# Products of gate and up, and sums of the intermediate's quarters, on VectorE in place of GpSimd

## The chip, the cores and the metric

The kernel runs on one core of one Trainium2 chip. The metric is the device time of one execution in microseconds (us), as the median of several runs; lower is better. A core has TensorE (PE in the rows, PEld for its weight loads), VectorE (DVE), ScalarE (ACT), GpSimd (POOL) and SyncE (SP), which issues the DMAs here. Each engine works through its own program in order, and they meet at semaphores only.

## The reference

One decoder layer on 512 tokens of width 2048, in float32: a norm, one input projection, two groups of attention heads, an output projection with a residual, then a norm and a SwiGLU feed-forward part with a residual, and a final norm. The change lies in the feed-forward part (`D_FF` is 5632):

```python
    x = x + jnp.concatenate([o_a, o_b], axis=-1) @ w_out[layer]
    h = rms_norm(x, norm_ffn[layer])
    x = x + (jax.nn.silu(h @ w_gate[layer]) * (h @ w_up[layer])) @ w_down[layer]
return rms_norm(x, norm_final)
```

## The kernel before

Every large matrix product is made in split precision. An operand is split into a high part, written by ScalarE, and a low part (the operand minus its high part), written by VectorE; TensorE multiplies low by high, high by low and high by high into one sum.

The feed-forward part goes over 11 blocks of 512 columns. A block has two **groups**: an even `n` makes the gate, the odd `n` after it the up projection (`n` is 0 to 21; `block` is `n // 2`). Each group computes its 512x512 output by a scheme of seven products of quarter size in place of eight (Winograd's form of Strassen's). The weights of a group are 1024x256 quadrants `A11`, `A21`, `A12`, `A22`; VectorE makes four sums of them (`w_up_sum`, 128x2048 each, called `w_sum1` to `w_sum4` by their semaphores), and every product takes its weights as two **pieces** of 128x1024, so a group has 14 pieces. For piece `k` of group `n`, ScalarE writes the high part (`piece_hi_of`, line 1288), VectorE the low part (`piece_lo_of`, line 1881), and TensorE then runs 24 matmuls of 128x256 on it (`product`, lines 2628, 2631 and 2633). The pieces lie in a ring of four (`W_RING`): ScalarE writes piece `p` once TensorE is through with piece `p - 4`.

The products are summed in PSUM and on VectorE: `u_and_v` (lines 1958 and 1963) at step 11 of the group, `c22` (line 1969) at step 13, and in the group after it `c12` (line 1974) at step 1 and `c21` (line 1979) at step 3. In a gate group they write the quarters of the block's intermediate `quarters`, and ScalarE puts SiLU on them; in an up group they write one shared buffer `up_stage`, and each must be multiplied into its quarter before the next may overwrite it. The first quarter (0,0) is multiplied by VectorE straight from PSUM (`h11`, line 1986). The three others were multiplied by **GpSimd** (`up_times_gate`, line 1028).

The intermediate goes to DRAM as seven operands of the later down projection: the quarters (0,0), (1,1), (1,0) and four sums of quarters. GpSimd made the sums too (`h_add`, line 1034), in place. For each of the seven, `j` from 0 to 6, ScalarE writes the high part into a stage of two slots (`h_hi_of`, line 1409), VectorE the low part (`h_lo_of`, line 1999), and SyncE stores both (line 891). ScalarE may fill a slot again only when the store from it two operands ago has landed (`h_saved`). `j` = 0 runs in the up group, `j` = 1 to 6 in the gate group of the next block; that is why the group with an even `n` after a block carries the extra work. The last block keeps its intermediate on the chip and needs the three products but no sums.

The order on each engine is written out by hand. On VectorE it is the loop `for n in range(1, DOWN0): for k in range(14)`, on ScalarE the same loop with

```python
                    if not up:
                        if k in (0, 2, 3, 4, 5, 7):
                            h_hi_of(ended, (0, 2, 3, 4, 5, 7).index(k) + 1)
```

after the piece of the same `k`. Further on ScalarE, step 5 begins with `copy_p1`, a copy out of PSUM (line 1415) for which TensorE waits before piece 4 (`p1_copied`). TensorE waits for `piece_lo_done` before each piece. The names in the rows: `w_all` is the ring of pieces, `raw` and part of `proj_q` the weight slots, `proj_q` also the quarters and sums, `late` the stage, `h_scratch` its place in DRAM.

Of the kernel before, what the change touches and what calls it, by code (L numbers as in the profile page):

```python
# [10 lines left out]
ALU = mybir.AluOpType  # L11
# [304 lines left out]
def build(nc, x, rel_bias, norm_mix, norm_ffn, w_in, b_in, cmp_pos_k, cmp_pos_v, cmp_k_w1,  # L316
# [7 lines left out]
    with ExitStack() as ctx:  # L324
# [679 lines left out]
        def _(pool):  # L1004
# [18 lines left out]
            def up_times_gate(block, made, f, t):  # L1023

                n = 2 * block + 1
                pool.wait_ge(made, n)
                pool.wait_ge(gate_silu, 4 * block + 4)
                nc.gpsimd.tensor_tensor(quarter(f, t), up_stage, quarter(f, t), ALU.mult)\  # L1028
                  .then_inc(h_made, 1)

            def h_add(block, k, dst, a, b, op):
                if block or k:
                    pool.wait_ge(h_sum, 4 * block + k)
                nc.gpsimd.tensor_tensor(quarter(*dst), quarter(*a), quarter(*b), op)\
                  .then_inc(h_sum, 1)

            for block in range(FF_BLOCKS):
                up_times_gate(block, c22_made, 1, 1)
                up_times_gate(block, c12_made, 0, 1)
                if block < LAST_BLOCK:  # L1040
                    pool.wait_ge(h_made, 3 * block + 2)
                    pool.wait_ge(h11_made, block + 1)
                    pool.wait_ge(h_lo_done, 7 * block + 2)
                    h_add(block, 0, (1, 1), (0, 1), (1, 1), ALU.add)
                    h_add(block, 1, (0, 1), (0, 0), (0, 1), ALU.subtract)
                    h_add(block, 2, (0, 0), (1, 1), (0, 0), ALU.subtract)
                up_times_gate(block, c21_made, 1, 0)
                if block < LAST_BLOCK:
                    pool.wait_ge(h_made, 3 * block + 3)
                    pool.wait_ge(h_lo_done, 7 * block + 6)  # L1050
                    h_add(block, 3, (1, 0), (1, 0), (0, 0), ALU.subtract)

# [428 lines left out]
        def _(dve):  # L1481
# [506 lines left out]

            def h_lo_of(block, j):
# [90 lines left out]
            for n in range(1, DOWN0):  # L2080
                block, up = divmod(n, 2)
                for k in range(14):
                    if k == 1 and n > 1:
                        if not up:
                            h_lo_of(block - 1, 1)
                        c12(n - 1)
                    if k == 3 and n > 1:
                        c21(n - 1)
# [8 lines left out]
                    if k == 13:  # L2097
                        c22(n)
# [668 lines left out]
```

## Time and profile before

| | |
|---|---|
| median of 3 runs | 2089.18 us (2087.47 to 2089.28) |
| profiled execution, its own time | 2084.46 us |
| its span, first to last instruction | 2082.7 us |
| granted TensorE clock, mean | 0.992 of full |
| busy: PE, DVE, ACT, POOL | 2031.4, 1562.6, 957.6, 201.6 us |
| groups `n` = 1 to 21 | 840.26 to 1649.04 us of the span |

The profile is of one execution, 4.7 us below the median of the runs. Each row of a timeline has the start of an instruction and its duration in us, and in brackets how long the engine stood idle before it and for whom. Matmuls overlap: each lasts about 0.28 us and the next starts 0.11 us later, so small gaps show in the starts and not in the busy time. Starts on VectorE lie up to 0.08 us before the end of the instruction ahead.

### The profile page before, as it was taken

Reading aid. Unit: us, or ns where it says so; the run is one execution under the profiler, and the core shown is the slowest. Engines: PE = TensorE matmul, PEld = TensorE weight load, DVE = VectorE, ACT = ScalarE, POOL = GpSimd, SP = SyncE. Lnnn points to the kernel's source line nnn. Section 1 sums busy time; section 2 is a strip of 40 time slices with the busy share of each in tenths; the row PEclk is TensorE's granted clock in tenths of the full one; section 3 lists DMA queues with packets and bytes.
Section 4 is the critical chain, followed back from the end, with each engine's and each line's share of the span. In section 5 each row is a group of like instructions: output and inputs, shape, how many; then the busy total and the mean of one; then the engine's idle time right before and its main releaser. Section 6 shows DMA issues by size and latency. Waiting matters only on the chain.

```text
span 2082.7 us, 32146 instructions
## 1 busy us (share of the span) xinstructions
PE 2031.4 (98%) x13205; PEld 1808.6 (87%) x13205; DVE 1562.6 (75%) x2154; ACT 957.6 (46%) x1476; POOL 201.6 (10%) x105
## 2 busy tenths in 40 slices
PE   8999999999979999999999999999999999999998
PEld 6888777776658889999999999999999988888886
DVE  6823567768752227888889889889889898988895
ACT  5212357667652227544444444444444433333343
POOL 4000000000000000213203203203203100000002
PEclk9999999999999999999999999999999999999999
DMA  7681212222035334345345345345345864664622
GB/s 264 215 213 60 62 56 62 66 62 56 6 130 193 121 101 142 102 144 199 129 154 192 128 161 191 123 152 193 128 157 181 303 216 170 240 208 177 242 102 82
DMA packets 197779, 306.46 MB, mean 147 GB/s; under 512 B 8640, under 2 KB 121344, under 8 KB 192512
## 3 DMA queue, kind: packets, MB, share of 16 engines
q1 hardware_dynamic: 197600, 304.38, 43.9%
q8 instruction: 105, 1.72, 0.3%
q14 instruction: 42, 0.34, 0.1%
q10 hardware_dynamic: 32, 0.01, 0.0%
HBM read 248.79 MB, written 55.57 MB: 146 GB/s over the span
## 4 chain that ended last, share of the span: by engine, by line
PE 94%; DVE 2%; issue 2%; ACT 2%; DMA 0%; POOL 0%; DVEq 0%; ACTq 0%; POOLq 0%
PE bank L2628 13%; PE bank L2633 12%; PE bank L2631 12%; PE bank L2685 6%; PE bank L2683 6%; PE bank L2680 6%; PE bank L2232 3%; PE bank L2234 3%; PE bank L2233 3%; PE bank L2495 3%; PE bank L2499 3%; PE bank L2497 3%; PE bank L2398 3%; PE bank L2517 2%; PE bank L2521 2%; PE bank L2519 2%
## 5 line engine op out<-in xcount | busy, mean ns | idle before, releaser
L1881 DVE TENSOR_TENSOR w_all<-raw,w_all 128x1024 fp32r<-128x1024 f32 x292 | 383.0, 1324 | 71.0 <-ACT w_all L1288 70.5
L1288 ACT ACTIVATE w_all<-raw 128x1024 fp32r<-128x1024 f32 x292 | 305.7, 1058 | 277.8 <-PE bank L2685 156.9
L2628 PE MATMUL bank<-x_T,w_all 128*128 128x256 f32 x1344 | 373.2, 278 | 0.0
L2633 PE MATMUL bank<-x_T,w_all 128*128 128x256 f32 x1344 | 372.2, 277 | 0.0
L2631 PE MATMUL bank<-x_T,w_all 128*128 128x256 f32 x1344 | 372.1, 277 | 0.0
L2628 PE MATMUL bank<-x_B,w_all 128*128 128x256 f32 x1008 | 279.5, 277 | 0.8 <-DVE w_all L1881 0.8
L2631 PE MATMUL bank<-x_B,w_all 128*128 128x256 f32 x1008 | 278.4, 276 | 0.0
L2633 PE MATMUL bank<-x_B,w_all 128*128 128x256 f32 x1008 | 278.4, 276 | 0.0
L2628 PEld LDWEIGHTS bank<-x_T,w_all 128*128 128x128 f32 x1344 | 252.3, 188 | 1.1 <-DVE w_all L1881 0.2
L2631 PEld LDWEIGHTS bank<-x_T,w_all 128*128 128x128 f32 x1344 | 252.4, 188 | 0.0
L2633 PEld LDWEIGHTS bank<-x_T,w_all 128*128 128x128 f32 x1344 | 252.3, 188 | 0.0
L1288 ACT ACTIVATE w_all<-proj_q 128x1024 fp32r<-128x1024 f32 x150 | 158.7, 1061 | 179.5 <-PE bank L2633 110.8
L1881 DVE TENSOR_TENSOR w_all<-proj_q,w_all 128x1024 fp32r<-128x1024 f32 x150 | 182.8, 1220 | 53.7 <-ACT w_all L1288 53.2
L1495 DVE TENSOR_TENSOR w_all<-raw,w_all 128x2048 fp32r<-128x2048 f32 x32 | 73.3, 2292 | 185.7 <-ACT w_all L1070 185.5
L1028 POOL TENSOR_TENSOR proj_q<-proj_q 128x512 f32<-128x512 f32 x33 | 68.2, 2068 | 1358.7 <-DVE proj_q L1969 1330.2
L2628 PEld LDWEIGHTS bank<-x_B,w_all 128*128 128x128 f32 x1008 | 189.2, 188 | 2.3 <-DVE w_all L1881 1.0
L2633 PEld LDWEIGHTS bank<-x_B,w_all 128*128 128x128 f32 x1008 | 189.3, 188 | 0.0
L2631 PEld LDWEIGHTS bank<-x_B,w_all 128*128 128x128 f32 x1008 | 189.2, 188 | 0.0
L1070 ACT ACTIVATE w_all<-raw 128x2048 fp32r<-128x2048 f32 x32 | 61.3, 1917 | 199.2 <-PE bank L2234 99.0
L2683 PE MATMUL bank<-w_all,x_B 128*128 128x512 f32 x320 | 124.5, 389 | 0.0
L2680 PE MATMUL bank<-w_all,x_B 128*128 128x512 f32 x320 | 124.5, 389 | 0.0
L2685 PE MATMUL bank<-w_all,x_B 128*128 128x512 f32 x320 | 124.5, 389 | 0.0
(297 smaller groups left out, 4307.9 us busy)
## 6 DMA issues: line engine op xcount, KB each, us to landing
raw<-in_w_gate SPq DMA_DIRECT2D x39, 1024.0 KB, 5.4
h_scratch<-late SPq DMA_DIRECT2D x70, 512.0 KB, 3.2
raw<-in_w_down SPq DMA_DIRECT2D x50, 512.0 KB, 5.2
proj_q<-in_w_up SPq DMA_DIRECT2D x22, 1024.0 KB, 6.6
raw<-in_w_up SPq DMA_DIRECT2D x22, 1024.0 KB, 7.7
x_B<-h_scratch SPq DMA_DIRECT2D x20, 1024.0 KB, 4.9
raw<-in_w_in SPq DMA_DIRECT2D x16, 1024.0 KB, 10.4
raw<-in_w_out SPq DMA_DIRECT2D x16, 1024.0 KB, 5.3
```

The costliest lines, as they stand in the source:

```text
L1028: nc.gpsimd.tensor_tensor(quarter(f, t), up_stage, quarter(f, t), ALU.mult)\
L1288: nc.scalar.activation(piece_hi(p), piece_raw(n, k), ACT.Copy).then_inc(piece_hi_done, 1)
L1495: nc.vector.tensor_tensor(w_lo[:, step % RING, 0:n], raw[:, step % RAW, 0:n], w_hi[:, step % RING, 0:n].bitcast(F32), ALU.subtract)\
L1881: nc.vector.tensor_tensor(piece_lo(p), piece_raw(n, k), piece_hi(p).bitcast(F32), ALU.subtract).then_inc(piece_lo_done, 1)
L2232: nc.tensor.matmul(dst[c][:, :], wh[:, t, cs], x_lo(t), start=start, stop=False)
L2233: nc.tensor.matmul(dst[c][:, :], wl[:, t, cs], x_hi(t), start=False, stop=False)
L2628: nc.tensor.matmul(dst, wh[:, t, cs], x_lo(x)[:, cols], start=start and part == 0 and t == 0 and a == 0, stop=False, skip_group_check=True)
L2631: nc.tensor.matmul(dst, wl[:, t, cs], x_hi(x)[:, cols], start=False, stop=False, skip_group_check=True)
L2633: done = nc.tensor.matmul(dst, wh[:, t, cs], x_hi(x)[:, cols], start=False, stop=part == 1 and t == 3, skip_group_check=True)
L2680: nc.tensor.matmul(dst[:, :], h_lo, wh[:, t, :], start=start and part == 0 and t == 0, stop=False, skip_group_check=True)
L2683: nc.tensor.matmul(dst[:, :], h_hi, wl[:, t, :], start=False, stop=False, skip_group_check=True)
L2685: done = nc.tensor.matmul(dst[:, :], h_hi, wh[:, t, :], start=False, stop=part == 1 and t == 1, skip_group_check=True)
```

## The change

The three products and the four sums of every block move from GpSimd's program to VectorE's. GpSimd keeps its work at the start of the kernel and in the last tiles. No other engine's program changes; the semaphores keep their names and counts.

```diff
--- GpSimd
-            for block in range(FF_BLOCKS):
-                up_times_gate(block, c22_made, 1, 1)
-                up_times_gate(block, c12_made, 0, 1)
-                if block < LAST_BLOCK:
-                    pool.wait_ge(h_made, 3 * block + 2)
-                    pool.wait_ge(h11_made, block + 1)
-                    pool.wait_ge(h_lo_done, 7 * block + 2)
-                    h_add(block, 0, (1, 1), (0, 1), (1, 1), ALU.add)
-                    h_add(block, 1, (0, 1), (0, 0), (0, 1), ALU.subtract)
-                    h_add(block, 2, (0, 0), (1, 1), (0, 0), ALU.subtract)
-                up_times_gate(block, c21_made, 1, 0)
-                if block < LAST_BLOCK:
-                    pool.wait_ge(h_made, 3 * block + 3)
-                    pool.wait_ge(h_lo_done, 7 * block + 6)
-                    h_add(block, 3, (1, 0), (1, 0), (0, 0), ALU.subtract)
+++ VectorE
+            def up_times_gate(block, made, f, t):
+
+                dve.wait_ge(made, 2 * block + 1)
+                dve.wait_ge(gate_silu, 4 * block + 4)
+                nc.vector.tensor_tensor(quarter(f, t), up_stage, quarter(f, t), ALU.mult)\
+                  .then_inc(h_made, 1)
+
+            def h_add(block, k):
+
+                if block or k:
+                    dve.wait_ge(h_sum, 4 * block + k)
+                if k == 0:
+                    dve.wait_ge(h_made, 3 * block + 2)
+                    dve.wait_ge(h11_made, block + 1)
+                    dve.wait_ge(h_lo_done, 7 * block + 2)
+                elif k == 3:
+                    dve.wait_ge(h_made, 3 * block + 3)
+                    dve.wait_ge(h_lo_done, 7 * block + 6)
+                dst, a, b, op = (...)[k]
+                nc.vector.tensor_tensor(quarter(*dst), quarter(*a), quarter(*b), op).then_inc(h_sum, 1)
@@ for n in range(1, DOWN0): for k in range(14):
                     if k == 1 and n > 1:
+                        c12(n - 1)
                         if not up:
+                            up_times_gate(block - 1, c12_made, 0, 1)
                             h_lo_of(block - 1, 1)
-                        c12(n - 1)
+                            h_add(block - 1, 0)
+                    if k == 2 and not up:
+                        h_add(block - 1, 1)
+                        h_add(block - 1, 2)
                     if k == 3 and n > 1:
                         c21(n - 1)
+                        if not up:
+                            up_times_gate(block - 1, c21_made, 1, 0)
+                    if k == 8 and not up:
+                        h_add(block - 1, 3)
                     if not up and k in (3, 4, 5, 6, 8):
                         h_lo_of(block - 1, (3, 4, 5, 6, 8).index(k) + 2)
...
                     if k == 13:
                         c22(n)
+                        if up:
+                            up_times_gate(block, c22_made, 1, 1)
                     piece_lo_of(n, k)
```

In the last block the two products (0,1) and (1,0) follow `c12` and `c21` in the first group of the down projection in the same way.

The first place is VectorE at the turn from an up group to the gate group after it, from step 1 to step 3. Line 1881 before and 1851 now is `piece_lo_of`, 1999 and 1992 `h_lo_of`, 1974 and 1944 `c12`, 2012 and 2005 the second weight sum, 1979 and 1949 `c21`; 1963 is now `up_times_gate` and 1980 `h_add`. Before:

```order
1213 L1999 TENSOR_TENSOR late<-proj_q,late 128x512 [waits h_hi_done]
1214 L1974 TENSOR_TENSOR proj_q<-proj_q,bank5 128x512 [waits h_made,piece_done]
1215 L1881 TENSOR_TENSOR w_all<-raw,w_all 128x1024 [waits piece_hi_done] x2
1216 L2012 TENSOR_TENSOR raw<-raw 128x2048 [waits piece_lo_done,w_sum1]
1217 L1979 TENSOR_TENSOR proj_q<-proj_q,bank7 128x512 [waits h_made,piece_done]
1218 L1999 TENSOR_TENSOR late<-proj_q,late 128x512 [waits h_hi_done]
1219 L1881 TENSOR_TENSOR w_all<-raw,w_all 128x1024 [waits piece_hi_done]
```

And now:

```order
1287 L1944 TENSOR_TENSOR proj_q<-proj_q,bank5 128x512 [waits h_made,piece_done]
1288 L1963 TENSOR_TENSOR proj_q<-proj_q 128x512 [waits gate_silu,c12_made]
1289 L1992 TENSOR_TENSOR late<-proj_q,late 128x512 [waits h_hi_done]
1290 L1980 TENSOR_TENSOR proj_q<-proj_q 128x512 [waits h11_made,h_lo_done,h_made,h_sum]
1291 L1851 TENSOR_TENSOR w_all<-raw,w_all 128x1024 [waits piece_hi_done]
1292 L1980 TENSOR_TENSOR proj_q<-proj_q 128x512 [waits h_sum] x2
1293 L1851 TENSOR_TENSOR w_all<-raw,w_all 128x1024 [waits piece_hi_done]
1294 L2005 TENSOR_TENSOR raw<-raw 128x2048 [waits piece_lo_done,w_sum1]
1295 L1949 TENSOR_TENSOR proj_q<-proj_q,bank7 128x512 [waits h_made,piece_done]
1296 L1963 TENSOR_TENSOR proj_q<-proj_q 128x512 [waits gate_silu,c21_made]
1297 L1992 TENSOR_TENSOR late<-proj_q,late 128x512 [waits h_hi_done]
1298 L1851 TENSOR_TENSOR w_all<-raw,w_all 128x1024 [waits piece_hi_done]
```

Five instructions have come in between `c12` and the low part of piece 3, and `c12` now stands ahead of the low part of operand 1. A sixth, the product (1,1), stands behind `c22` in step 13 of the group before.

The second place is VectorE from step 6 to step 10 of a gate group (2022 and 2015 are the fourth weight sum). Before:

```order
1225 L1999 TENSOR_TENSOR late<-proj_q,late 128x512 [waits h_hi_done]
1226 L1881 TENSOR_TENSOR w_all<-raw,w_all 128x1024 [waits piece_hi_done] x2
1227 L2022 TENSOR_TENSOR raw<-raw 128x2048 [waits piece_lo_done,w_sum3]
1228 L1999 TENSOR_TENSOR late<-proj_q,late 128x512 [waits h_hi_done]
1229 L1881 TENSOR_TENSOR w_all<-raw,w_all 128x1024 [waits piece_hi_done] x3
```

And now:

```order
1252 L1992 TENSOR_TENSOR late<-proj_q,late 128x512 [waits h_hi_done]
1253 L1851 TENSOR_TENSOR w_all<-raw,w_all 128x1024 [waits piece_hi_done] x2
1254 L2015 TENSOR_TENSOR raw<-raw 128x2048 [waits piece_lo_done,w_sum3]
1255 L1980 TENSOR_TENSOR proj_q<-proj_q 128x512 [waits h_lo_done,h_made,h_sum]
1256 L1992 TENSOR_TENSOR late<-proj_q,late 128x512 [waits h_hi_done]
1257 L1851 TENSOR_TENSOR w_all<-raw,w_all 128x1024 [waits piece_hi_done] x3
```

The last sum now comes behind the fourth weight sum, directly ahead of the low part of operand 6, which needs its high part from ScalarE.

## Rows read from the trace of the kernel before

**Rows 1.** The page: busy time, share of the span, instructions of three engines.

```profile
PE 2031.4 (98%) x13205; PEld 1808.6 (87%) x13205; DVE 1562.6 (75%) x2154; ACT 957.6 (46%) x1476; POOL 201.6 (10%) x105
```

**Rows 2.** Groups 2, 4, 5, 20: us; PE, PEld, DVE, ACT, POOL busy; clock; DMA share, GB/s.

```profile
878.52:918.37 39.85, 39.07 (x338) 38.62 (x337) 37.14 (x30) 19.27 (x23) 12.52 (x5) 1.00 0.52 173
...
956.63:995.30 38.67, 38.67 (x338) 38.42 (x337) 35.98 (x30) 19.32 (x23) 9.96 (x4) 1.00 0.53 178
995.30:1033.56 38.26, 38.26 (x338) 38.26 (x337) 31.11 (x26) 17.09 (x19) 5.77 (x4) 1.00 0.43 138
...
1572.10:1610.78 38.68, 38.68 (x338) 38.43 (x337) 35.98 (x30) 19.32 (x23) 10.30 (x4) 1.00 0.52 178
```

**Rows 3.** Timeline of TensorE at the starts of pieces 3 and 5, group 4.

```profile
964.68 0.28 PE L2633 MATMUL bank<-x_T,w_all 128*128 128x256 f32 x1
964.86 0.38 PE L2628 MATMUL bank<-x_T,w_all 128*128 128x256 f32 x1
...
970.31 0.28 PE L2633 MATMUL bank<-x_B,w_all 128*128 128x256 f32 x1
970.54 0.38 PE L2628 MATMUL bank<-x_B,w_all 128*128 128x256 f32 x1
```

**Rows 4.** Timeline of VectorE, from the end of group 3 through group 4.

```profile
940.33 0.69 DVE L1958 TENSOR_TENSOR proj_q<-proj_q,bank 128x512 f32<-128x512 f32 x1 [0.40 <-PE bank L2633]
941.05 0.69 DVE L1963 TENSOR_TENSOR proj_q<-proj_q,bank 128x512 f32<-128x512 f32 x1
...
947.57 0.68 DVE L1969 TENSOR_TENSOR proj_q<-proj_q,bank 128x512 f32<-128x512 f32 x1
...
949.77 1.86 DVE L1881 TENSOR_TENSOR w_all<-raw,w_all 128x1024 fp32r<-128x1024 f32 x1 [0.38 <-ACT w_all L1288]
951.55 0.68 DVE L1999 TENSOR_TENSOR late<-proj_q,late 128x512 fp32r<-128x512 f32 x1
952.15 0.67 DVE L1974 TENSOR_TENSOR proj_q<-proj_q,bank 128x512 f32<-128x512 f32 x1
...
955.21 2.36 DVE L1881 TENSOR_TENSOR w_all<-raw,w_all 128x1024 fp32r<-128x1024 f32 x1 [1.25 <-ACT w_all L1288]
957.49 3.38 DVE L2012 TENSOR_TENSOR raw<-raw 128x2048 f32<-128x2048 f32 x1
...
962.50 2.31 DVE L1881 TENSOR_TENSOR w_all<-raw,w_all 128x1024 fp32r<-128x1024 f32 x1
...
966.47 2.28 DVE L2017 TENSOR_TENSOR raw<-raw 128x2048 f32<-128x2048 f32 x1
...
969.27 1.21 DVE L1881 TENSOR_TENSOR w_all<-raw,w_all 128x1024 fp32r<-128x1024 f32 x1
...
973.46 3.20 DVE L2022 TENSOR_TENSOR raw<-raw 128x2048 f32<-128x2048 f32 x1
...
977.18 1.21 DVE L1881 TENSOR_TENSOR w_all<-raw,w_all 128x1024 fp32r<-128x1024 f32 x1
```

**Rows 5.** Timeline of GpSimd, the same stretch.

```profile
955.20 6.83 POOL L1034 TENSOR_TENSOR proj_q<-proj_q 128x512 f32<-128x512 f32 x3
961.99 1.74 POOL L1028 TENSOR_TENSOR proj_q<-proj_q 128x512 f32<-128x512 f32 x1
971.56 2.94 POOL L1034 TENSOR_TENSOR proj_q<-proj_q 128x512 f32<-128x512 f32 x1 [7.84 <-DVE late L1999]
```

**Rows 6.** Timeline of ScalarE and VectorE, the same stretch, three places in it.

```profile
951.39 1.06 ACT L1288 ACTIVATE w_all<-raw 128x1024 fp32r<-128x1024 f32 x1
...
961.39 1.18 DVE L1999 TENSOR_TENSOR late<-proj_q,late 128x512 fp32r<-128x512 f32 x1
...
966.11 0.63 ACT L1409 ACTIVATE late<-proj_q 128x512 fp32r<-128x512 f32 x1 [5.49 <-DMA h_scratch<-late]
...
967.12 1.05 ACT L1288 ACTIVATE w_all<-raw 128x1024 fp32r<-128x1024 f32 x1
```

**Rows 7.** The same turn in the first pair of groups: VectorE.

```profile
870.91 0.68 DVE L1969 TENSOR_TENSOR proj_q<-proj_q,bank 128x512 f32<-128x512 f32 x1
```

More of the change, by code:

```diff
@@ L1020, in _ @@
                 nc.gpsimd.tensor_tensor(in_square[k % 4], x_k, x_k, ALU.mult).then_inc(squared, 1)
[L1023 to L1035, printed above, removed]
-            for block in range(FF_BLOCKS):
-                up_times_gate(block, c22_made, 1, 1)
-                up_times_gate(block, c12_made, 0, 1)
-                if block < LAST_BLOCK:
-                    pool.wait_ge(h_made, 3 * block + 2)
-                    pool.wait_ge(h11_made, block + 1)
-                    pool.wait_ge(h_lo_done, 7 * block + 2)
-                    h_add(block, 0, (1, 1), (0, 1), (1, 1), ALU.add)
-                    h_add(block, 1, (0, 1), (0, 0), (0, 1), ALU.subtract)
-                    h_add(block, 2, (0, 0), (1, 1), (0, 0), ALU.subtract)
-                up_times_gate(block, c21_made, 1, 0)
-                if block < LAST_BLOCK:
-                    pool.wait_ge(h_made, 3 * block + 3)
-                    pool.wait_ge(h_lo_done, 7 * block + 6)
-                    h_add(block, 3, (1, 0), (1, 0), (0, 0), ALU.subtract)
             for i in range(TT):
@@ L1987, in h11 @@
                   .then_inc(h11_made, 1)
+            def up_times_gate(block, made, f, t):
[13 more added lines that the diff above has]
+                    dve.wait_ge(h_lo_done, 7 * block + 6)
+                dst, a, b, op = (((1, 1), (0, 1), (1, 1), ALU.add), ((0, 1), (0, 0), (0, 1), ALU.subtract),
+                                 ((0, 0), (1, 1), (0, 0), ALU.subtract),
+                                 ((1, 0), (1, 0), (0, 0), ALU.subtract))[k]
+                nc.vector.tensor_tensor(quarter(*dst), quarter(*a), quarter(*b), op).then_inc(h_sum, 1)
             def h_lo_of(block, j):
@@ L2148, in _ @@
                             c12(LAST_UP)
+                            up_times_gate(LAST_BLOCK, c12_made, 0, 1)
                         if k == 3:
                             c21(LAST_UP)
+                            up_times_gate(LAST_BLOCK, c21_made, 1, 0)
                             h_lo_of(LAST_BLOCK, 2)
```

## The prediction
> **What bounds the kernel now.** I read the page first. TensorE is busy 98% of the span, VectorE 75%, GpSimd 10% [rows 1]: with the time set by TensorE, an edit on other engines can only win back what TensorE loses in waits, or add to it. How much that is, the stretches of single groups tell. An up group takes 38.26 us (38.26 / 14 = 2.73 us a piece), the gate group beside it 38.67 us [rows 2], for the same 336 matmuls. The gate groups 4 to 20 are nine, each 0.41 longer, which makes 9 x 0.41 = 3.7 us. The first one, group 2, takes 39.85 us [rows 2], 1.59 more than an up group. So **all that TensorE loses on this work is 3.7 + 1.6 = 5.3 us**, and no gain can be larger. The granted clock is 1.00 in all these stretches, so no part of it is the clock.
>
> Where the 0.41 sits: two matmuls in group 4 start late, at 964.86 and 970.54, 0.18 and 0.23 us after the one before in place of 0.11 [rows 3], and the gap behind a late one is doubled too. They open pieces 3 and 5. The low part of piece 3 ends on VectorE at 962.50 + 2.31 = 964.81, that of piece 5 at 969.27 + 1.21 = 970.48 [rows 4]; TensorE starts 0.05 us later. So VectorE (with ScalarE ahead of it at piece 5) is what ends last there, by a hair: it is a delay of some 0.2 us twice in 77 us. Piece 8 is next: its low part ends at 978.39 [rows 4], and TensorE begins it near 956.63 + 8 x 2.73 + 0.4 = 978.9, so 0.5 us are left.
>
> Why VectorE is late just there: low parts of 128x1024 take 1.21 us at 969.27 but 1.86, 2.36 and 2.31 at 949.77, 955.21 and 962.50, a weight sum 2.28 at 966.47 but 3.38 and 3.20 at 957.49 and 973.46 [rows 4], a low part of an operand 1.18 at 961.39 [rows 6] but 0.68 at 951.55. The long ones at 955 to 964 lie under GpSimd's three sums and its product, the one at 973.46 under its last sum [rows 5]. The excess is 0.65 + 1.15 + 1.10 + 1.10 + 0.50 + 0.92 = **5.4 us per pair of groups**. `c12` at 952.15, with one operand in PSUM, takes 0.67 [rows 4].
>
> **What the change costs and frees, part by part.** VectorE gets 3 products and 4 sums of 128x512 per pair of groups, on operands in SBUF. Undisturbed ones of that size take 0.67 to 0.69, and the next starts 0.60 later (951.55 to 952.15), or 0.72 later if it waits for the one just made (940.33 to 941.05) [rows 4]. Seven at 0.60 plus four such waits at 0.12 make 4.7 us, against 5.4 us freed: in total VectorE's load stays as it is. Bounds for a moved instruction: 0.60, and 1.10, the pace of one that is disturbed (1.18 less 0.08). I take 0.60, as with GpSimd idle nothing is left to disturb it. GpSimd loses all its work in these groups, and no one waits for it any more; DMAs are issued by SyncE only, in the same order, and none is moved. The waits that now stand on VectorE hold back what is queued behind them (the low parts), so their place matters:
>
> The turn into group 4, by these paces. The end of the piece that starts ScalarE's copy at 951.39 [rows 6] is also what `c12` waits for, so `c12` starts at about 951.45. Then product 952.2, low part of operand 1 952.8, first sum 953.5, low part of piece 1 954.1 (pace 1.14), two sums 955.2 and 955.95, piece 2 956.55, second weight sum 957.7 (pace 2.21), `c21` 959.9, product 960.6, low part of operand 2 961.2 to 961.9, piece 3 961.8 to 963.0. Now that last one ends at 964.81, and TensorE could take it at about 964.8: **1.8 us of margin in place of none**. The sums' inputs are all VectorE's own or long there.
>
> Piece 5 hangs on ScalarE. It stands at 966.11 for the store of operand 2 [rows 6], 966.11 - (961.39 + 1.18) = 3.54 us after the low part of that operand. With that low part ending at 961.9 it goes on at 965.4, its copy of piece 5 ends 2.1 us later (967.12 + 1.05 - 966.11) at 967.5, and the low part runs to 968.8, against 970.3 needed: 1.5 us of margin.
>
> Piece 8 is the tightest. VectorE: low parts of pieces 6 and 7 and the operand between end the row at 971.6, weight sum to 973.8, the last sum to 974.5; ScalarE's high part of operand 6 (0.63) to 975.1 and of piece 8 (0.53 + 0.4 behind it) to 976.1, VectorE's low part of piece 8 to 977.4, against 956.63 + 8 x 2.73 = 978.5 needed: about 1.1 us. This is the one place where the change makes a chain longer (sum after weight sum, VectorE standing 0.65 us for ScalarE), and it is paid by the 3.20 that becomes 2.28 and by what is won before.
>
> So in the nine later gate groups both stops go: **3.7 us** gained. In group 2 VectorE comes to the turn later: its `c22` starts 878.52 - 870.91 = 7.6 us ahead of the group [rows 7, 2], in group 4 956.63 - 947.57 = 9.1 us ahead [rows 4]. Of these 1.5 us some 0.4 us are taken up by idle time it has there, so the margins 1.8, 1.5 and 1.1 shrink to about 0.7, 0.4 and 0.0. Bounds for what group 2 gives back: 0 and 1.6 us. I take 1.0, since two of three margins stay positive. In the up groups one product comes in behind `c22`, 0.72 us ahead of the low part of piece 13; VectorE is busy 31.11 of 38.26 us in an up group [rows 2], so 7 us of idle time lie there to take it, and TensorE doesn't see it. The last block's two products stand in the first down group, which has no sums, and are counted at nothing on the same ground.
>
> **Sum**: 3.7 + 1.0 = 4.7 us less. Against the profiled execution that is 2084.46 - 4.7 = 2079.8 us; its own time is 4.7 below the median of the runs, 2089.18, so the forecast for the median is **2084.5 us**. A measurement of this kernel can tell about 0.2%, 4.2 us, from no change, and the forecast is just beyond that.
>
> The Trainium skill, page "SBUF — State Buffer", section "Who interferes with whom", says that a VectorE instruction with two SBUF inputs and a GpSimd instruction that reads SBUF contend for a shared port under an exclusive lock, and that the loser blocks for the whole instruction. The trace agrees with who contends (0.67 for `c12`, 2.31 for a low part) but shows less than a full block: the longest addition is 1.15 us, while GpSimd's last sum takes 2.94 [rows 5]. By a full block VectorE would be freed of up to 9.96 us in group 4 [rows 2] and all margins would be wider; the sum would still end at 5.3 us.
>
> **The rivals.**
>
> *A, the forecast*: both stops gone in nine groups, part of group 2's. 3.7 to 5.3 us less, 2083.9 to 2085.5.
>
> *B, the stops stay or move*: TensorE also waits before piece 4 for a copy that ScalarE makes behind the stand for the store, and piece 8 hangs on a longer chain. If the store takes 5 us at times or the hand-over at piece 8 costs 0.3 us more at each of three steps, a stop of 0.1 to 0.4 us comes back per gate group. For it: margins of 1 us are small beside such a chain. Against it: the store's time repeats, as all later groups have the same length [rows 2]. Gain 0 to 3.7, 2085.5 to 2089.2.
>
> *C, slower: VectorE itself late.* If a moved instruction costs not 0.60 but the disturbed pace of 1.10, the five between `c12` and piece 3 add 2.5 us to a margin of 1.8, so TensorE stops 0.7 us at piece 3, about 0.3 more at piece 5 and 1.0 at piece 8: 2.0 us, ten times, 20 us in place of 5.3, so 15 us slower, 2104. It decides from 0.60 + 1.8 / 5 = 0.96 us a piece of work. Against it: the 0.60 pace is seen between two of 128x512 [rows 4], and the cause of the long ones is gone. The Trainium skill, page "VectorE: DVE Perf Modes", section "The DRAIN you can't avoid", has a flush of about the duration less 266 ns between two VectorE instructions, 0.41 us here, so by that page, as an estimate, 1.09 us for each, which is this case. The trace does not show such a gap.
>
> *D, the move gives nothing since GpSimd was not the cause*: the low parts are long for another reason, such as DMA traffic. Then 4.7 us of work come on top of a VectorE that is already last: about C's size, 2100 to 2110. Against it: each long instruction lies under a row of GpSimd and the others do not [rows 4, 5].
>
> **How the numbers follow.** A 0.70, B 0.20, C 0.05, D 0.05. The line of 4.2 us lies inside A's 3.7 to 5.3, and the medians of such runs differ by about 1 us: of A I give 0.44 to faster and 0.26 to within 0.2%. B is within, 0.20 (0.01 of it may be faster by luck). C and D are slower, with 0.02 of them small enough to be within. That gives faster 0.45, within 0.47, slower 0.08. The range takes in A with 1 us of the runs' own spread below, and B up to no change: 2083.0 to 2089.3 us; C and D are left out.
>
> **What would show it.** In the profile after: GpSimd empty in the groups; line 1851's low parts at 1.21 us and line 2005 at 2.29 throughout; the products and sums at 0.68; group 4 at 38.26 us like its neighbours (step right), or 38.4 and more (B: see whether piece 4, 5 or 8 opens late); group 2 near 38.9. Wrong outright would be products over 0.9 us, low parts still over 1.8, or a gate group above 38.7.

## The result, and the profile after

The changed kernel took 2081.18 us (median of 6 runs, 2076.67 to 2084.36), the kernel before beside it 2089.78 (6 runs, 2087.47 to 2093.01): a ratio of 0.9956, 95% interval 0.9942 to 0.9970. The forecast was 2084.5 with a range of 2083.0 to 2089.3; the direction was right, and the measured time lies 1.8 us below the range. The change was measured twice more in the experiments, with 0.9973 and 0.9987, so the 8.6 us between these first medians are probably more than the change gives; that is taken up below.

The page of the changed kernel, its busy times, against [rows 1]:

```profile
PE 2023.9 (98%) x13205; PEld 1804.7 (87%) x13205; DVE 1556.2 (75%) x2227; ACT 952.9 (46%) x1476; POOL 34.4 (2%) x32
```

VectorE has 73 instructions more and is busy 6.4 us less; 167 us have left GpSimd. TensorE is busy 7.5 us less. Where that lies, the stretches of groups 2, 3, 4, 5 and 20 show, with the columns of [rows 2], and above them the whole stretch ahead of group 1:

```profile
0.00:835.74 835.74, 794.05 (x4278) 648.30 (x4279) 487.08 (x1211) 402.00 (x860) 22.02 (x24) 0.99 0.36 113
...
874.00:913.23 39.23, 39.23 (x339) 39.16 (x337) 35.41 (x34) 18.39 (x22) 0.00 (x0) 1.00 0.54 182
913.23:952.34 39.11, 39.11 (x339) 39.11 (x338) 32.26 (x31) 17.43 (x19) 0.00 (x0) 1.00 0.42 135
952.34:990.72 38.38, 38.38 (x339) 38.33 (x338) 34.21 (x33) 18.51 (x22) 0.00 (x0) 1.00 0.53 179
990.72:1028.98 38.26, 38.26 (x339) 38.26 (x338) 32.37 (x31) 17.45 (x19) 0.00 (x0) 1.00 0.42 138
...
1564.62:1602.88 38.26, 38.26 (x339) 38.26 (x338) 34.22 (x33) 18.51 (x22) 0.00 (x0) 1.00 0.54 180
```

GpSimd is empty in every group. From group 5 on all groups, gate and up, take 38.26 us. In group 4 VectorE is busy 34.21 us where it was 35.98 [rows 2], although the stretch holds three instructions more (33 for 30). Groups 1 to 21 take 1641.13 - 835.74 = 805.4 us, before 808.8: **3.4 us less in the groups**. The other 4.5 us between the two profiled executions (2084.46 to 2076.67) are there before group 1 begins: it starts at 835.74, before at 840.26, in code that the change does not touch.

VectorE's timeline in group 4, against [rows 4] and [rows 6]:

```profile
950.99 1.41 DVE L1980 TENSOR_TENSOR proj_q<-proj_q 128x512 f32<-128x512 f32 x2
952.32 1.22 DVE L1851 TENSOR_TENSOR w_all<-raw,w_all 128x1024 fp32r<-128x1024 f32 x1
953.45 2.29 DVE L2005 TENSOR_TENSOR raw<-raw 128x2048 f32<-128x2048 f32 x1
...
956.37 0.69 DVE L1963 TENSOR_TENSOR proj_q<-proj_q 128x512 f32<-128x512 f32 x1
956.98 0.68 DVE L1992 TENSOR_TENSOR late<-proj_q,late 128x512 fp32r<-128x512 f32 x1
957.58 1.22 DVE L1851 TENSOR_TENSOR w_all<-raw,w_all 128x1024 fp32r<-128x1024 f32 x1
...
970.38 0.68 DVE L1980 TENSOR_TENSOR proj_q<-proj_q 128x512 f32<-128x512 f32 x1
971.82 0.69 DVE L1992 TENSOR_TENSOR late<-proj_q,late 128x512 fp32r<-128x512 f32 x1 [0.76 <-ACT late L1379]
972.77 1.23 DVE L1851 TENSOR_TENSOR w_all<-raw,w_all 128x1024 fp32r<-128x1024 f32 x1 [0.26 <-ACT w_all L1258]
```

Every low part is 1.22 us (1.21 to 1.23 in all the groups; 1.86 to 2.36 at this place before), the second weight sum 2.29 (3.38), a moved instruction 0.69, and the next starts 0.61 later, or 0.72 in the pair of sums. The low part of piece 3 ends at 958.80; piece 3 is due at 952.34 + 3 x 2.72 = 960.5, so 1.7 us are left. The low part of piece 8 ends at 974.00, and piece 8 is due at 952.34 + 8 x 2.72 = 974.1: nothing is left there. The same places in group 20, on VectorE:

```profile
1569.26 0.68 DVE L1992 TENSOR_TENSOR late<-proj_q,late 128x512 fp32r<-128x512 f32 x1
...
1584.34 1.22 DVE L1851 TENSOR_TENSOR w_all<-raw,w_all 128x1024 fp32r<-128x1024 f32 x1 [0.26 <-ACT w_all L1258]
```

and ScalarE, which stands for the store of operand 2:

```profile
1573.03 0.63 ACT L1379 ACTIVATE late<-proj_q 128x512 fp32r<-128x512 f32 x1 [4.43 <-DMA h_scratch<-late]
```

Here the store is there 1573.03 - 1569.94 = 3.1 us after the low part (4.2 in group 4, from 957.66 to 961.87), and the low part of piece 8 ends at 1585.56 against 1564.62 + 21.8 = 1586.4 needed: 0.8 us are left.

### The profile page after: what moved, and what is told of

It reads as the page before. It is cut to its first block, busy times and chain, and to the rows that moved or that the text cites. A ratio compares the mean times of both kernels' runs of the same rounds, so it can differ in the third digit from the quotient of the medians.

```text
span 2074.8 us, 32146 instructions
## 1 busy us (share of the span) xinstructions
PE 2023.9 (98%) x13205; PEld 1804.7 (87%) x13205; DVE 1556.2 (75%) x2227; ACT 952.9 (46%) x1476; POOL 34.4 (2%) x32
## 4 chain that ended last, share of the span: by engine, by line
PE 95%; DVE 2%; ACT 2%; issue 1%; DMA 0%; DVEq 0%; ACTq 0%
PE bank L2634 13%; PE bank L2637 13%; PE bank L2639 13%; PE bank L2689 6%; PE bank L2691 6%; PE bank L2686 6%; PE bank L2238 3%; PE bank L2240 3%; PE bank L2239 3%; PE bank L2501 3%; PE bank L2503 3%; PE bank L2505 3%; PE bank L2404 3%; PE bank L2523 2%; PE bank L2527 2%; PE bank L2525 2%
## 5 line engine op out<-in xcount | busy, mean ns | idle before, releaser
L1851 DVE TENSOR_TENSOR w_all<-raw,w_all 128x1024 fp32r<-128x1024 f32 x292 | 352.4, 1220 | 58.6 <-ACT w_all L1258 58.3
L2238 PE MATMUL bank<-act_lo,w_all 128*128 128x512 f32 x272 | 107.4, 395 | 0.6 <-DVE w_all L1485 0.6
```

The lines of the kernel that those rows point to most:

```text
L1851: nc.vector.tensor_tensor(piece_lo(p), piece_raw(n, k), piece_hi(p).bitcast(F32), ALU.subtract).then_inc(piece_lo_done, 1)
L2238: nc.tensor.matmul(dst[c][:, :], wh[:, t, cs], x_lo(t), start=start, stop=False)
```

## The experiments

`control`, `again`, `products_only` and `early_sum` ran on one chip, `dummy_work`, `sums_only`, `three_extra` and `six_extra` on a second, the others on a third; those on one chip share the runs of the kernel before. "Groups" is the time from the start of group 1 to that of the down projection (21 groups; without any loss 21 x 38.26 = 803.5 us).

**The two kernels again.** `control` is the kernel before, `again` the changed one, neither edited.

> The kernel before, unchanged, against itself. Theory 1 (the change acts in the groups of the gate and up projections alone; what the six runs showed beyond that is the granted clock, which drops at places the change does not touch): ratio 1.000, gate groups 4 to 20 again at 38.67 us, group 2 at 39.9, but the first matmul of group 1, which stood at 840.26 us, moves by a few us from one profile to the next, with the number of matmuls at half clock ahead of it. Theory 2 (the change also shortens something ahead of the groups, by 4 to 5 us): group 1 starts at 840 again, within 1 us.

> The changed kernel, unchanged, against the kernel before on one chip. Theory 1: 3.4 to 5.3 us less, ratio 0.9975 to 0.9985, with group 1 starting where the control's does give or take the clock's drops. Theory 2: 8 to 9 us less, ratio 0.9956, and group 1 starts near 835.7 as in the first profile. Both: gate groups 38.26, group 4 about 38.4.

`control`: 2088.23 against 2087.15 us, ratio 1.0007 (0.9996 to 1.0018). `again`: 2081.30, ratio 0.9973 (0.9962 to 0.9983), 5.9 us less. In their profiles the groups take 811.6 and 804.9 us. The control's are longer than the 808.8 that I predicted from, and its gate groups are not all at the 38.67 expected. Groups 4 and 6 of `control`:

```profile
956.61:995.60 38.99, 38.99 (x338) 38.81 (x337) 35.98 (x30) 19.22 (x23) 9.97 (x4) 1.00 0.52 176
...
1033.86:1073.26 39.40, 39.40 (x338) 39.15 (x337) 36.09 (x30) 19.33 (x23) 10.31 (x4) 1.00 0.54 175
```

The two groups lose 0.73 and 1.14 us there in place of 0.41. Several pieces behind a stop have their matmuls 118 ns apart and not 113 (2.83 us a piece). So in some executions a stop comes with a loss beyond its length, and what a removed stop gives back varies as well.

In `again` one later gate group, 4, has a stop. ScalarE, then TensorE, at its piece 4:

```profile
963.24 0.64 ACT L1379 ACTIVATE late<-proj_q 128x512 fp32r<-128x512 f32 x1 [6.06 <-DMA h_scratch<-late]
963.78 0.58 ACT L1385 ACTIVATE proj_q<-bank 128x512 f32<-128x512 f32 x1
```

```profile
963.96 0.28 PE L2639 MATMUL bank<-x_T,w_all 128*128 128x256 f32 x1
964.41 0.38 PE L2634 MATMUL bank<-x_B,w_all 128*128 128x256 f32 x1 [0.17 <-ACT proj_q L1385]
```

The store of operand 2 came 963.24 - 958.52 = 4.7 us after its low part, the copy behind it ended at 964.36, and TensorE stood for the copy: the first gap is 0.45 in place of 0.11. That is rival B's chain, in one group of ten.

**Products alone.** The three products as in the changed kernel; the four sums stay on GpSimd.

```diff
--- VectorE, of the changed kernel
-                            h_add(block - 1, 0)
-                    if k == 2 and not up:
-                        h_add(block - 1, 1)
-                        h_add(block - 1, 2)
-                    if k == 8 and not up:
-                        h_add(block - 1, 3)
+++ GpSimd: the loop over h_add and its waits as before, without up_times_gate
```

> Only the three products move to VectorE, the four sums stay on GpSimd. Theory 1: the long instructions on VectorE are those under a GpSimd instruction, so low parts and weight sums under the sums stay long (2.3 and 3.4 us), those under the products become short; VectorE comes to piece 3 about 1 us earlier than before; gate groups between 38.26 and 38.67, time 0 to 4 us less than before. If GpSimd were not the cause of the long ones (rival D), they would be long in the same places whatever GpSimd does, and the added products would make the gate groups longer than 38.67.

2081.11 us, ratio 0.9974 (0.9962 to 0.9987), the same as `again`. Groups 4 and 8:

```profile
957.71:996.27 38.56, 38.52 (x338) 38.33 (x337) 34.95 (x31) 18.74 (x22) 6.68 (x3) 1.00 0.53 178
...
1034.53:1072.79 38.26, 38.26 (x338) 38.26 (x337) 34.76 (x31) 18.86 (x22) 7.82 (x3) 1.00 0.55 180
```

With 7.82 us of GpSimd's sums still inside it, group 8 has no stop. Group 4 has one, at piece 4 (a gap of 0.31 us), and group 16 one at piece 6 (0.55 us, 38.78 in all). In group 8, GpSimd, then VectorE:

```profile
1031.54 7.61 POOL L1026 TENSOR_TENSOR proj_q<-proj_q 128x512 f32<-128x512 f32 x3 [57.71 <-DVE late L2009]
```

```profile
1034.60 3.38 DVE L2022 TENSOR_TENSOR raw<-raw 128x2048 f32<-128x2048 f32 x1
...
1040.22 1.21 DVE L1868 TENSOR_TENSOR w_all<-raw,w_all 128x1024 fp32r<-128x1024 f32 x1
```

The weight sum is as long as before (3.38). But GpSimd's three sums start 3.0 us ahead of the group in place of 1.4 (955.20 against 956.63 [rows 2, 5]), as no product stands ahead of them, and end at 1039.15. The low part of piece 3 comes behind them, takes 1.21 us in place of 2.31 and is done 1.3 us ahead of its time (1041.43 against 1034.53 + 8.16). So **the products alone give what the change gives**; contention need not be gone, it has only to be short enough, or early enough, for the low parts to be in time.

**Sums alone.** The products stay on GpSimd, and VectorE waits for them ahead of its sums and low parts.

```diff
--- VectorE, of the changed kernel
-                            up_times_gate(block - 1, c12_made, 0, 1)
-                            up_times_gate(block - 1, c21_made, 1, 0)
-                            up_times_gate(block, c22_made, 1, 1)
+++ GpSimd
+            for block in range(FF_BLOCKS):
+                up_times_gate(block, c22_made, 1, 1)
+                up_times_gate(block, c12_made, 0, 1)
+                up_times_gate(block, c21_made, 1, 0)
```

> Only the four sums move to VectorE, the three products stay on GpSimd, so VectorE stands for GpSimd's product (0,1), about 2 us, before its first sum. Theory 1: what VectorE wins on short instructions it loses on this wait; operand 2's low part comes no earlier than before; gate groups 38.6 to 40, the time 3 us less to 10 us more than the kernel before. If the hand-over to GpSimd did not matter (only the load), gate groups 38.26.

2086.94 us, ratio 0.9994 (0.9983 to 1.0005): no difference that can be told. Group 4, and TensorE at its piece 8:

```profile
956.25:994.82 38.57, 38.51 (x339) 38.34 (x337) 35.06 (x32) 18.38 (x22) 1.67 (x1) 1.00 0.53 178
```

```profile
977.90 0.28 PE L2645 MATMUL bank<-x_T,w_all 128*128 128x256 f32 x1
978.24 0.35 PE L2640 MATMUL bank<-x_T,w_all 128*128 128x256 f32 x1
```

The stops at pieces 3 and 5 are gone and one of 0.3 us stands at piece 8 in each gate group from 4 on (the gap is 0.34 in place of 0.11, and the next 0.19). Only 1.67 us of GpSimd are left in the group, yet it is not faster than with 7.82. VectorE shows two reasons, with GpSimd's product below it:

```profile
953.69 0.69 DVE L1993 TENSOR_TENSOR proj_q<-proj_q 128x512 f32<-128x512 f32 x1 [1.25 <-POOL proj_q L1028]
...
961.30 2.31 DVE L1864 TENSOR_TENSOR w_all<-raw,w_all 128x1024 fp32r<-128x1024 f32 x1
```

```profile
960.86 1.67 POOL L1028 TENSOR_TENSOR proj_q<-proj_q 128x512 f32<-128x512 f32 x1 [7.26 <-DVE proj_q L1962]
```

The first sum stands 1.25 us for a product of GpSimd: a hand-over. And the low part of piece 3 lies under the product of 1.67 us and takes 1.1 us longer than 1.22: contention again, at the place where it hurts. It ends 7.36 us behind the start of the group (963.61 against 956.25); in the changed kernel that is 6.46 us (958.80 against 952.34). These 0.9 us fit with 0.6 us free, as found below, and a stop of 0.3.

**Work on GpSimd that nobody waits for.** The changed kernel, with GpSimd multiplying a spare buffer of 128x256 by itself 14 times per pair of groups. The kernel's own work is all still done.

```diff
+                for sem_, value, count in ((c22_made, n, 2), (c12_made, n, 8), (c21_made, n, 2),
+                                           (w_sum3, n + 1, 2)):
+                    pool.wait_ge(sem_, value)
+                    for _ in range(count):
+                        pool.wait_ge(junk_done, made)
+                        nc.gpsimd.tensor_tensor(junk[:, :], junk[:, :], junk[:, :], ALU.mult)\
+                          .then_inc(junk_done, 1)
```

> The changed kernel, and beside it GpSimd multiplies a spare buffer by itself (14 products of 128x256 in each pair of groups, at the times of its old work). Nobody waits for them, and the output is untouched. Theory 1 (VectorE's instructions on two SBUF operands are long because GpSimd reads SBUF beside them): low parts of 2.3 us and weight sums of 3.4 us come back, and as VectorE now has its own work and the delays, gate groups are longer than 38.67: 39.5 to 45 us, the time 10 to 60 us more than the changed kernel's. If the delays came from waiting for GpSimd's results and not from its mere running, nothing changes: gate groups 38.26. Side question, the half-clock matmuls at 298 and 507 us, which three profiles with feed-forward work on GpSimd show and three without do not: if they go with GpSimd's program they are here, if they are chance they are here or not.

2125.68 us against 2086.91, ratio 1.0184 (1.0168 to 1.0199). Group 4:

```profile
958.50:1001.08 42.58, 39.13 (x339) 38.57 (x338) 38.94 (x35) 18.57 (x22) 11.28 (x9) 1.00 0.49 165
```

VectorE in it, and then GpSimd:

```profile
958.80 2.12 DVE L1996 TENSOR_TENSOR proj_q<-proj_q 128x512 f32<-128x512 f32 x2
...
962.39 2.69 DVE L2021 TENSOR_TENSOR raw<-raw 128x2048 f32<-128x2048 f32 x1
965.01 0.67 DVE L1965 TENSOR_TENSOR proj_q<-proj_q,bank 128x512 f32<-128x512 f32 x1
...
967.36 1.63 DVE L1867 TENSOR_TENSOR w_all<-raw,w_all 128x1024 fp32r<-128x1024 f32 x1
...
969.51 1.21 DVE L1867 TENSOR_TENSOR w_all<-raw,w_all 128x1024 fp32r<-128x1024 f32 x1
```

```profile
956.85 8.71 POOL L1035 TENSOR_TENSOR junk<-junk 128x256 f32<-128x256 f32 x6
965.77 2.14 POOL L1035 TENSOR_TENSOR junk<-junk 128x256 f32<-128x256 f32 x2 [0.20 <-DVE proj_q L1965]
```

Nobody waits for this work and it moves no data of the kernel, so all it can do is disturb. Each VectorE instruction under a row of GpSimd is longer by about 0.4 us (1.63 for 1.22, 2.12 for 1.41 in the pair), where 2.3 us for a low part was expected; `c12` and `c21`, with an operand in PSUM, are not (0.67); the low part at 969.51, behind both rows of GpSimd shown, is 1.21 again. The gap ahead of piece 3 is 2.5 us in each gate group from 4 on. This is rival D's time without its cause: the moved work on top of a GpSimd that goes on costs 39 us.

How long one of them lasts follows from who starts first. In `sums_only` the low part starts at 961.30 under a product that ends at 962.53, 1.23 us later, and is 2.31 - 1.22 = 1.09 us longer. In the kernel before, the low part at 949.77 [rows 4] starts 0.78 us ahead of the end of this product, and is 0.64 longer:

```profile
948.34 2.21 POOL L1028 TENSOR_TENSOR proj_q<-proj_q 128x512 f32<-128x512 f32 x1 [50.78 <-DVE proj_q L1969]
```

The weight sum at 973.46 starts 1.04 us ahead of the end of GpSimd's last sum [rows 5], and is 3.20 - 2.28 = 0.92 longer. Each time the addition is what is left of the GpSimd instruction, less 0.12 to 0.14 us. So the one that starts second stands until the first is through. It holds for GpSimd too: its last sum starts 1.80 us ahead of the end of two low parts (at 973.36), and is 2.94 - 1.29 = 1.65 us longer than its first sum at 955.20. And a low part at 952.75, 0.15 us ahead of a product on GpSimd, has its 1.21 us.

**How much the margins hold.** The changed kernel with 2, 3 or 6 products of a spare 128x256 buffer on VectorE behind the two sums of step 2, each waiting for the one before; the kernel's work is all done.

```diff
                         h_add(block - 1, 1)
                         h_add(block - 1, 2)
+                        spare(3)
```

> The changed kernel with three idle products of 128x256 on VectorE (0.47 us each, so 1.4 us) between the two sums and the low part of piece 2 in each gate group. The prediction's margin at piece 3 is 1.8 us; the profile after shows that the low part of operand 2, through its store, ScalarE's wait and its copy out of PSUM, leaves only 0.2 us at piece 4. Theory 1: TensorE stops at piece 4 and not at 3, by about 1.4 - 0.2 = 1.2 us a gate group, 39.4 us. If VectorE's low parts were the nearest limit, as in the prediction, 38.3 us.

> The same with six idle products (2.8 us). Theory 1: every further us is paid in full, 2.6 us at piece 4 and what piece 8 adds: 40.9 to 41.5 us a gate group, some 28 us more than the changed kernel. If the low parts were the nearest limit: 2.8 - 1.8 = 1.0 us, 39.3 us a gate group.

> The changed kernel with two idle products of 128x256 on VectorE ahead of the low part of piece 2 (0.94 us). Three of them made gate groups of 38.93 and six 40.31, which puts the margin of the changed kernel at about 0.8 us: gate groups 38.3 to 38.5. By the prediction's margin of 1.8: 38.26.

One run each: 2089.80 us with two, 2085.91 with three, 2103.15 with six, spans 2087.9, 2084.0 and 2101.3. With two products the run is longer than with three: group 1 starts at 843.01 in it, and at 837.88 with three. A single time says little here, and the groups say much. Group 6 of `two_extra`, group 8 of `three_extra`, group 4 of `six_extra`:

```profile
1039.10:1077.55 38.45, 38.45 (x338) 38.33 (x337) 34.89 (x35) 18.51 (x22) 0.00 (x0) 1.00 0.54 179
```

```profile
1109.26:1148.18 38.92, 38.92 (x338) 38.82 (x337) 35.37 (x36) 18.75 (x22) 0.00 (x0) 1.00 0.54 177
```

```profile
960.49:1000.80 40.31, 39.41 (x339) 38.91 (x338) 36.59 (x39) 18.51 (x22) 0.00 (x0) 1.00 0.51 170
```

What the products hold back VectorE by, is the time from their start to that of the low part behind them; with two, and with six:

```profile
1039.08 0.88 DVE L1992 TENSOR_TENSOR junk<-junk 128x256 f32<-128x256 f32 x2
1039.87 1.22 DVE L1853 TENSOR_TENSOR w_all<-raw,w_all 128x1024 fp32r<-128x1024 f32 x1
```

```profile
960.47 2.72 DVE L1992 TENSOR_TENSOR junk<-junk 128x256 f32<-128x256 f32 x6
963.11 1.22 DVE L1853 TENSOR_TENSOR w_all<-raw,w_all 128x1024 fp32r<-128x1024 f32 x1
```

So 0.79 us with two, 1.25 with three (1109.25 to 1110.50) and 2.64 with six, and the groups are 0.19, 0.66 and 2.05 us above 38.26. Each time **0.6 us is free** (0.60, 0.59, 0.59), and beyond it every microsecond is paid in full. Most gate groups from 4 on have the length of the one shown; groups 4, 10 and 16 of `two_extra` (39.19, 38.89, 39.38) and 16 of `three_extra` (39.62) are longer, each with a store that took more than its 3.1 us or a slower pace of the matmuls. The stop opens at piece 8 with two (a gap of 0.2 us), mainly at piece 8 with three (0.6 us, or 0.2 and less where pieces 4 to 7 go at 118 ns; in two groups piece 4 opens late as well), and at piece 3 only with six, where TensorE loses 1.11 us: there 2.64 - 1.11 = 1.5 us were free. Either figure counts the doubled gap behind a stop, some 0.1 us, as lost. The expectations had the stop at piece 4 first and the groups at 39.4 with three and 40.9 to 41.5 with six; both came out shorter (38.93, 40.31), and the one for two (38.3 to 38.5) held. VectorE was 75% busy over the whole, and each gate group had 0.6 us to give at this place.

**Two versions that might be faster.** `early_sum` moves the last sum one step earlier, ahead of the fourth weight sum; `both_early` also moves the low part of operand 2 from step 3 to step 2.

```diff
                         h_add(block - 1, 2)
+                        h_lo_of(block - 1, 2)           (both_early only)
...
-                    if k == 8 and not up:
-                        h_add(block - 1, 3)
...
+                    if k == 7 and not up:
+                        h_add(block - 1, 3)
                     if k == 7:
                         w_up_sum(n, 4)
```

> The change, with the last of the four sums ahead of the fourth weight sum instead of behind it. Theory 1: the chain to piece 8 becomes 2.2 us shorter; the stop of 0.13 us at piece 8 in group 4 and part of what group 2 still loses go, which is 0.1 to 0.5 us in all, so the time is that of the changed kernel within what can be measured, and group 4 is 38.26 us. If the chain to piece 8 were not what ends last there, group 4 stays at 38.4.

> The change, with the last sum ahead of the fourth weight sum and the low part of operand 2 ahead of the low part of piece 2 (four us earlier, so that its store has landed long before ScalarE needs the slot). Theory 1: the stop of 0.3 to 0.4 us at piece 4, which three of the four profiles of such kernels show once in group 4 and nowhere later, is ScalarE's stand for that store, and goes, as does the one at piece 8; all gate groups from 4 on 38.26 us and group 2 under 39; 0.5 to 1.5 us less than the changed kernel, which the timing can hardly tell. If the stop at piece 4 has another cause, group 4 is again 38.6 or 39.1.

`early_sum`: 2079.92 us, ratio 0.9959 (0.9947 to 0.9972), beside `again` with 0.9973 (0.9962 to 0.9983). `both_early`: 2079.53, ratio 0.9972 (0.9963 to 0.9981), beside `again_2` with 0.9987 (0.9976 to 0.9997). Both beat the kernel before clear of the noise; against the changed one they are 1.4 and 3.4 us lower by medians, and the intervals overlap in both cases. Group 4 of `early_sum` is not the 38.26 expected but 38.63: its stop at piece 8 is gone, and one at piece 4 (a gap of 0.37 us), behind a store of 4.6 us, has come. ScalarE in group 4 of `both_early`, and the group:

```profile
959.31 0.60 ACT L1385 ACTIVATE proj_q<-bank 128x512 f32<-128x512 f32 x1 [1.14 <-PE bank L2640]
...
963.80 0.63 ACT L1379 ACTIVATE late<-proj_q 128x512 fp32r<-128x512 f32 x1 [2.95 <-DMA h_scratch<-late]
```

```profile
953.67:991.93 38.26, 38.26 (x339) 38.26 (x337) 34.02 (x33) 18.75 (x22) 0.00 (x0) 1.00 0.54 179
```

The copy that frees piece 4 now comes ahead of the stand for a store, and waits only for TensorE; group 4 has no stop. So the mechanism is seen, but it was good for a few tenths of a microsecond in one or two groups, and the groups as a whole take 805.6 us, as in `again_2`. The rest of the difference by medians is not shown to be its work.

**The two kernels a third time**, on the chip of `both_early`.

> The changed kernel once more, on the chip of the run above. Theory 1, with what the control showed (a gate group of the kernel before loses 0.41 us in one execution and up to 0.73 and 1.1 in another, since the matmuls behind a stop keep a pace of 118 ns in place of 113 for some pieces): 4 to 8 us less than before, ratio 0.9965 to 0.9980; the whole stretch of groups 1 to 21 within 1.5 us of 805.

> The kernel before, one more profile. Theory 1: the up groups 38.26, the gate groups 38.67 or 38.99 with pieces 5 to 7 at 2.83 us in place of 2.72 in the latter, so that groups 1 to 21 take 809 to 812 us; the start of group 1 anywhere from 836 to 842.

`again_2`, the changed kernel: 2082.93 us (11 runs) against 2086.32 (21), ratio 0.9987 (0.9976 to 0.9997), 3.4 us less by medians and 2.7 by the ratio. `control_2`, one run of the kernel before: 2089.11. The groups take 805.6 and 809.5 us, but group 1 starts at 842.99 and 844.18. The stretch ahead of group 1, and two inside it, in the profile of before:

```profile
0.00:840.26 840.26, 798.92 (x4277) 652.03 (x4278) 487.17 (x1210) 402.22 (x860) 21.89 (x24) 0.98 0.36 112
...
290.00:295.00 5.00, 3.18 (x21) 2.37 (x19) 3.46 (x13) 3.49 (x7) 0.00 (x0) 1.00 0.00 0
295.00:300.00 5.00, 3.09 (x14) 2.64 (x15) 4.84 (x18) 4.93 (x14) 0.00 (x0) 0.79 0.22 56
```

in `again`:

```profile
295.00:300.00 5.00, 2.77 (x17) 2.46 (x18) 4.84 (x17) 4.93 (x14) 0.00 (x0) 1.00 0.23 56
```

and in `again_2`:

```profile
295.00:300.00 5.00, 3.03 (x14) 2.60 (x15) 4.84 (x18) 4.95 (x13) 0.00 (x0) 0.84 0.22 56
```

TensorE stands for other engines near 290 us; in some executions the granted clock then falls to its lower level, 1.2 GHz, for part of the next 5 us (mean 0.79, 0.84), in others it stays at 2.4. Added up from the clock records of the traces, the time at the lower level ahead of group 1 is 27.3 us in before and 17.1 in after, and 27.3, 20.5 and 34.1 in `control`, `again` and `again_2`. The start of group 1 goes with it through all 14 profiles: 835.7 and 836.8 us at 17.1, 837.9 to 839.2 at 20.5, 838.6 at 23.9, 840.2 to 841.3 at 27.3, 841.7 at 30.7, 843.0 at 34.1, 843.0 and 844.2 at 37.5. The same kernel falls on both sides (`again` and `again_2`), and so do kernels with and without work on GpSimd, so this is the execution, not the change. The runs without a trace agree: of the 31 of the kernel before on the first chip, the 8 with a mean granted clock of 0.994 or more have a median of 2084.2 us, the 13 with 0.991 or less 2087.7.

## Why the prediction was right or wrong, step by step

**All that TensorE loses on this work is 5.3 us**: right for the profile at hand, low as a mean. The groups of the kernel before took 808.8, 811.6 and 809.5 us in three profiles; against 803.5 that is 5.3, 8.1 and 6.0.

**5.4 us freed on VectorE, 4.7 added**: right. 0.69 us for a moved instruction, the next 0.61 or 0.72 later, low parts 1.22, and VectorE's busy time for the whole kernel nearly as it was.

**Margins**: at piece 3 predicted 1.8, found 1.7 by the rows (1.5 by idle work). At piece 8 predicted 1.1, found 0.8 by the rows (0.6 by idle work) in the later groups and 0.0 in group 4, where the store of operand 2 takes 4.2, 4.7 and 4.8 us in the three profiles in place of the 3.54 of one row. That row was itself the exception of its profile: the other nine gate groups of the kernel before have 3.1 us, at the same length of 38.67. So rival B's "the store's time repeats, as all later groups have the same length" was a wrong reading: equal lengths do not show it. VectorE's stand for ScalarE there was 0.76 us, not 0.65. Piece 4, which hangs on the same store, was named in rival B and not walked.

**Both stops go in nine groups, 3.7 us**: right from group 6 on in all three profiles (38.26 us each). Group 4 loses 0.12, 0.86 and 0.79 us, rival B in one group of ten; some 0.4 of the 0.86 is the pace of 118 ns and not a stop.

**Group 2 gives 1.0, near 38.9 us**: 39.23, 38.81 and 38.77, so it gave 0.6 to 1.1. As the margins of 0.7, 0.4 and 0.0 had it, piece 8 alone opens late, but the stop there costs only 0.14, 0.14 and 0.46 us; the rest is the pace of 118 ns, which the prediction did not have.

The sum over the groups, 4.7 us less, compares with a mean of 810.0 before (808.8, 811.6, 809.5) and 805.3 now (805.4, 804.9, 805.6), so **4.7**. That the figures agree is luck in part: the three profiles of the kernel before differ by up to 2.8 us, and the first two profiles, before and after, are 3.4 apart.

**The step that failed is the one from this sum to a median and its range**: "its own time is 4.7 below the median of the runs, 2089.18, so the forecast for the median is 2084.5", with "the medians of such runs differ by about 1 us". A median of three runs was a poor anchor. Over 31 runs the kernel before had 2087.15, over 21 on another chip 2086.32, over the 6 of the comparison 2089.78, and `control`, the same code, 2088.23: medians of one kernel differ by up to 3.5 us. From 2087.15 the same 4.7 us give 2082.5, and the medians of the changed kernel were 2081.18, 2081.30 and 2082.93. From 2082.5, this spread of 3.5 us reaches down to 2079, and a range that held it would have held the measured 2081.18. The profile spoke for it: a clock of 0.992 and a profiled time 4.7 us from the median say that executions differ, in a place that I did not read.

What stays open is the first ratio. It is 9 us, the two later ones 6 and 3, and the intervals of the first and the last do not meet (0.9970 and 0.9976): an interval from one set of runs did not hold the difference between sets. The profile has 3.4 us of the first in the groups and 4.5 ahead of them. That the clock ahead of group 1 moves single executions is shown; that it also set the medians of the first comparison is not, as the clocks of its runs of the kernel before are not on record.

**Rival C** fell with the rows above: 0.61 us, not 1.10. The Trainium skill, page "VectorE: DVE Perf Modes", section "The DRAIN you can't avoid", has a flush of roughly the duration less 266 ns after every instruction, 0.42 us here as an estimate; the starts of `up_times_gate` and `h_lo_of` at 956.37 and 956.98 lie 0.61 apart, less than the 0.69 that the first lasts, so no flush is shown on top of the duration. **Rival D** fell with `dummy_work`: idle GpSimd work lengthens the low parts by itself. The Trainium skill, page "SBUF — State Buffer", section "Who interferes with whom", speaks of an exclusive lock: who issues first has the shared pair for its whole instruction, and the other blocks. The traces agree on the pair of engines, on which instructions (a PSUM operand, none) and on the lock: each addition above is what is left of the instruction that started first, less 0.12 to 0.14 us. The prediction read "less than a full block" out of 1.15 us against a last sum of 2.94, and that reading was wrong: the block lasts only for the rest of the other's instruction, and the 2.94 is itself a sum that VectorE held up, against 1.29 us for the first of the three at 955.20 us. By the lock, the excess of 5.4 us is the whole of it, and not up to 9.96.

## What to carry to other kernels

Where one engine's work slows another through contention, moving the work onto the slowed engine can cost nothing in its busy time (here VectorE's fell by 6.4 us); what counts is whether each piece is in time, and three of seven instructions were enough. Test such a margin with idle work of known size: it gave 0.6 us, where the engine's busy share said 25% idle. Anchor a forecast of a few microseconds on many runs, and look for what differs between executions in code that the change does not touch, before you give a range.

## What the runs showed of the hardware

- Code ahead of the change, equal in all kernels, ended at 835.7 to 844.2 us over 14 profiles, 8.4 us apart, with 17.1 to 37.5 us at 1.2 GHz in it.
- A VectorE instruction with both operands in SBUF that starts under a GpSimd instruction is longer by what is left of that instruction, less 0.12 to 0.14 us (0.64 for 0.78, 0.92 for 1.04, 1.09 for 1.23). One that starts first keeps its time, 1.21 us, and so does one with an operand in PSUM, 0.67 us.
- At a granted clock of 1.00, matmuls of 128x256 come 113 ns apart, but in stretches of ten pieces and more 118 ns (21 gaps from 911.81 to 914.29 in the changed kernel): group 3 of it takes 39.11 us in place of 38.26, with no stop in it. Ten of the 14 profiles have such an up group, most often group 1. Pieces 8 and 9 have 117 ns even in the groups of 38.26 us. The cause is open.
- The same 118 ns stand behind short stops in some executions: group 6 of `control` loses 1.14 us with two stops that cost 0.41 in the profile of before.
- The store of operand 2, 128x512 in two parts, was there 3.1 us after the low part in most gate groups of all profiles, but 3.5 to 4.8 us after it in group 4 of ten of the 14 profiles. What it met there is not shown.
